# Two heads' score products issued in turn in different row tiles of TensorE, and two heads' value products in different column tiles

## The chip, the cores and the metric

One Trainium2 chip, eight cores. Each core computes 64 of the 512 output rows and reads all the weights; the cores don't talk to each other. The metric is the time of the slowest core in device microseconds, as the median of three runs. The engines of a core are TensorE (PE in the rows; PEld is its weight load), VectorE (DVE), ScalarE (ACT), GpSimd (POOL) and SyncE (SP), which issues the weight DMAs. They run side by side, each in the order of its own program, and wait for one another on semaphores.

## The reference, cut to what matters

One decoder layer: a mixer with 16 heads of width 64, a cross-attention into 256 memory tokens, and a gated feed-forward block, each followed by a layer norm.

```python
h = x @ w_in[l]                                  # queries, keys, values of all heads
fox_out = fox_attention(...)                     # 4 heads: softmax(q k^T / 8 + forget bias) v
diff_out = diff_attention(...)                   # 4 heads: two maps of width 32 each,
                                                 #   p0 - lam * p1, then v, then an rms norm
dil_out = dilated_mixture_attention(...)         # 8 heads: softmax(q k^T / 8 + bias) v
mix = jnp.concatenate([fox_out, diff_out, dil_out], axis=2).reshape(B, S, MIX_W) @ w_o[l]
x = layer_norm(ALPHA * x + mix, ...)
x = layer_norm(ALPHA * x + memory_cross_attention(x, mem, ...), ...)
x = layer_norm(ALPHA * x + conv_glu_ffn(x, ...), ...)
```

## The kernel before

A core works on `NQ` = 66 queries (its 64 rows and two before them for the convolution) against all 512 keys. Keys and queries lie transposed, two heads above each other: head `2k` in partitions 0 to 63 of tile `k`, head `2k+1` in partitions 64 to 127. A differential head's 64 rows are its two maps of 32.

**Products.** Products that must be exact to float32 are made of three: both operands are split into a rounded high part and a remainder (`q_hi`, `q_lo`, `k_hi`, `k_lo`, and `w_hi`, `w_lo` for the weights), and high by high, high by low and low by high are summed in PSUM. ScalarE rounds (`round_strip`), VectorE subtracts (`split_low`). The value products and the transposes take plain float32; each such product shows as two MATMUL records (a transpose shows as one).

**The attention stage.** The 16 heads are 16 steps, in the order of `ORDER`: steps 0, 1, 4, 5 are differential heads, steps 2, 3, 6, 7 forgetting heads and steps 8 to 15 dilated heads. Steps `2p` and `2p+1` are the two heads of one tile (pair `p`). Each step passes through five things:

- TensorE, `scores(s)` (L765): three products of 64 rows, 66 columns and 512 keys into PSUM bank 4 or 5 (three for each of its two maps of 32 rows, in a differential step; the code issues the first map's three, then the second's);
- VectorE adds the bias and takes the maximum (`score`, L1569, semaphore `scored`), ScalarE takes the exponential (`exps`, L1214, `exp_done`), VectorE divides (`norm`, L1579 or L1584, `normed`);
- TensorE, `turn(s)` (L780): four transposes into bank 6;
- ScalarE copies them out (`keep_probs`, L1221, `prob_t_ready`) to `prob_t`, which has two places;
- TensorE, `weigh_values(s)` (L799): four products of 128 rows (tokens), 64 columns (the head's width) and 66 queries, into partitions 0 to 63 or 64 to 127 of bank 7. VectorE copies a pair's result out (`keep_output`, `o_evac`).

**Slots.** The steps are woven into other TensorE work in 20 slots. Slots 0 to 15 each begin with half a unit of the key and value projections: 12 products (L689 for values, L671 for keys). Slots 16, 17 and 18 begin with three, two and one unit of the output projection (L732). After that a slot runs, in this order, `sum_squares` (L808, in slots 6 and 12), `weigh_values(s-1)`, `turn(s)` and `scores`. `turn_step` gives step 0 to 7 to slots 2 to 9 and step 8 to 15 to slots 12 to 19; `score_step` gives them to slots 0 to 7 and 10 to 17. VectorE and ScalarE run over the same slots. In its slot VectorE runs `low_keys` (slots 10, 12, 14, 16), `score` of the step that TensorE scored a slot ago, `norm` of the step to be turned, `keep_output` (odd steps), `make_bias`, and a `split_low`. ScalarE runs `exps`, `find_rms` (slots 6 and 12: `rms_scaled`, waited for by `turn(4)` and `turn(8)`), in odd slots a `round_strip` of a coming unit, then `keep_keys` or `keep_values`, then `keep_probs`. A `round_strip` in an odd slot waits until TensorE has used up the unit whose place it fills, which is the end of that slot's twelve products. In slots 16 to 19 both engines also split the weights ahead (`AHEAD_ACT`, `AHEAD_VEC`).

**Around it.** The projections ahead of the stage end at 73.8 us. After slot 19 the last output projection unit waits for VectorE's `keep_output(7)` (`last_o_hi`), then follow the first norm, the cross-attention to about 236 us, and eleven feed-forward groups. Weights come in units of 512 KB into 13 ring slots (17 and 21 later). A load waits for the split, or the use, of the unit whose slot it takes, and the loads stand in one row on SP. In the feed-forward part `down_pair` (L1091) multiplies in two column tiles in turn, in float32.

## Time and profile before

| | us |
|---|---|
| median of 3 runs (lowest, highest) | 341.11 (340.97, 341.51) |
| the profiled execution | 341.4 |
| its span, from the first to the last instruction of its slowest core, core 6 | 339.6 |
| spans of the eight cores | 335.9 to 339.6 |
| attention slots 0 to 19 in the span | 73.8 to 159.0 |
| TensorE busy over the span | 319.8 (94%) |

The profile is that of core 6. A MATMUL record's duration holds the way through the array, so that records overlap: what a product costs is the distance from its start to the next one's start. In a timeline a row is one instruction or a run of equal ones (x8: eight), with the start, and the time from the first one's start to the last one's end. Brackets at a row's end give idle time of the engine ahead of it and what ended it. A tile shape such as 64*66 is the stationary operand (rows * columns), and the next pair is the moving operand.

### The profile page before, as it was taken

The numbers are of one execution on the slowest core, as the hardware profiler recorded it, in microseconds if no ns is written. First come the engines' busy times: TensorE is split into PE (matmuls) and PEld (weight loads), VectorE is DVE, ScalarE is ACT, GpSimd is POOL, SyncE is SP. The second block draws the span as 40 slices with busy tenths as digits, with TensorE's granted clock in tenths as the row PEclk, the third lists the DMA queues.
The fourth block names the chain that finished last, engine by engine and source line by source line (L and its number), as shares of the span: only waits on it lengthen the run. The fifth ranks groups of instructions, "written<-read, shape, count | busy, mean of one in ns | idle before, by whom it ended". The sixth has DMA issues, their size and how long they took to land.

```text
span 339.6 us, 4723 instructions; the slowest of 8 cores (335.9 to 339.6 us)
## 1 busy us (share of the span) xinstructions
PE 319.8 (94%) x1703; PEld 215.3 (63%) x1703; DVE 202.2 (60%) x420; ACT 169.3 (50%) x311; POOL 30.8 (9%) x23
## 2 busy tenths in 40 slices
PE   6899999999999999999899999899999999989990
PEld 5676778566676777656569999776555444434430
DVE  2741332858579357579723448778779666555246
ACT  3643231856364244486215557573698566543240
POOL 0029804180000000000000000000000000000000
PEclk9799999999999999999999999999999999999996
DMA  7999967495100031377999940999999999999001
GB/s 177 318 252 360 333 213 241 103 307 175 47 0 2 0 124 65 124 257 245 303 317 362 323 179 10 325 306 326 322 303 347 318 331 341 347 309 345 33 3 31
DMA packets 21094, 74.91 MB, mean 221 GB/s; under 512 B 2373, under 2 KB 2501, under 8 KB 20685
## 3 DMA queue, kind: packets, MB, share of 16 engines
q1 hardware_dynamic: 20618, 71.43, 64.6%
q10 hardware_dynamic: 453, 3.17, 3.2%
q8 instruction: 14, 0.23, 0.3%
q14 instruction: 9, 0.07, 0.1%
HBM read 74.32 MB, written 0.27 MB: 220 GB/s over the span
## 4 chain that ended last, share of the span: by engine, by line
PE 69%; DMA 14%; DVE 8%; SPq 3%; issue 2%; POOL 1%; ACT 1%; DVEq 0%; ACTq 0%
PE ps L689 12%; PE ps L732 12%; DMA prob_rows<-stream 10%; PE ps L671 9%; PE ps L1065 7%; DMA tab_rows<-tables 4%; PE ps L924 4%; PE ps L765 4%; PE ps L1049 3%; PE ps L1091 3%; PE ps L984 2%; DVE w_lo L1447 2%; PE ps L799 2%; PE ps L935 2%; PE ps L968 2%
## 5 line engine op out<-in xcount | busy, mean ns | idle before, releaser
L1137 ACT ACTIVATE w_hi<-ring 128x1024 fp32r<-128x1024 f32 x42 | 43.5, 1055 | 34.2 <-PE ps L671 13.0
L1447 DVE TENSOR_TENSOR w_lo<-ring,w_hi 128x1024 fp32r<-128x1024 f32 x33 | 40.7, 1257 | 9.1 <-ACT w_hi L1137 8.6
L671 PE MATMUL ps<-x_hi,w_hi 128*128 128x512 f32 x64 | 26.9, 420 | 3.6 <-DVE x_lo L1465 2.8
L1214 ACT ACTIVATE prob_rows<-prob_rows,neg_max 66x512 f32<-66x512 f32 x20 | 14.4, 722 | 23.1 <-DVE neg_max L1569 23.1
L689 PE MATMUL ps<-w_hi,x_hi 128*128 128x512 f32 x64 | 25.9, 405 | 0.0
L671 PE MATMUL ps<-x_hi,w_lo 128*128 128x512 f32 x64 | 25.8, 403 | 0.0
L671 PE MATMUL ps<-x_lo,w_hi 128*128 128x512 f32 x64 | 25.7, 402 | 0.0
L689 PE MATMUL ps<-w_lo,x_hi 128*128 128x512 f32 x64 | 25.0, 391 | 0.0
L689 PE MATMUL ps<-w_hi,x_lo 128*128 128x512 f32 x64 | 24.9, 390 | 0.0
L610 POOL TENSOR_TENSOR w_lo<-ring,w_hi 128x1024 fp32r<-128x1024 f32 x9 | 21.4, 2403 | 23.8 <-ACT w_hi L1137 23.8
L1381 ACT ACTIVATE bias_rows<-ps,cols 128x64 f32<-128x64 f32 x44 | 15.0, 402 | 16.1 <-PE ps L1076 16.1
L1498 DVE TENSOR_TENSOR k_lo<-ps,k_hi 128x512 fp32r<-128x512 f32 x8 | 5.5, 692 | 26.7 <-ACT k_hi L1143 26.7
L1569 DVE CUSTOM_DVE_ANT_0 prob_rows<-ps,bias_rows 66x512 f32<-66x512 f32 x20 | 13.4, 682 | 11.6 <-issue 11.3
L671 PEld LDWEIGHTS ps<-x_hi,w_hi 128*128 128x128 f32 x64 | 12.5, 195 | 10.7 <-issue 3.2
L1091 PE MATMUL ps<-ring,mem_q_flat 128*64 128x512 f32 x56 | 17.3, 602 | 0.0
L1800 DVE SCALAR_TENSOR_TENSOR bias_rows<-ps,cols,bias_rows 128x64 f32<-128x64 f32 x44 | 10.4, 277 | 10.7 <-ACT bias_rows L1381 10.7
L1447 DVE TENSOR_TENSOR w_lo_more<-ring,w_hi_more 128x1024 fp32r<-128x1024 f32 x11 | 13.3, 1220 | 4.7 <-ACT w_hi_more L1137 4.7
L1065 PE MATMUL ps<-w_hi,in_hi 128*66 128x512 f32 x34 | 16.0, 470 | 0.0
L1049 PE MATMUL ps<-ring,tab_rows 128*66 128x512 f32 x32 | 15.3, 602 | 0.0
L689 PEld LDWEIGHTS ps<-w_hi,x_hi 128*128 128x128 f32 x64 | 12.0, 188 | 5.3 <-issue 2.9
L1447 DVE TENSOR_TENSOR w_lo_last<-ring,w_hi_last 128x1024 fp32r<-128x1024 f32 x12 | 14.5, 1221 | 1.0 <-ACT w_hi_last L1137 1.0
L671 PEld LDWEIGHTS ps<-x_hi,w_lo 128*128 128x128 f32 x64 | 12.4, 194 | 2.8
(243 smaller groups left out, 718.5 us busy)
## 6 DMA issues: line engine op xcount, KB each, us to landing
ring<-stream SPq DMA_DIRECT2D x95, 512.0 KB, 11.8
extra<-stream SPq DMA_DIRECT2D x19, 512.0 KB, 14.8
prob_rows<-stream SPq DMA_DIRECT2D x8, 512.0 KB, 15.3
forget_rows<-stream SPq DMA_DIRECT2D x6, 512.0 KB, 15.9
x_raw<-x_window SPq DMA_DIRECT2D x8, 256.0 KB, 7.5
ring<-stream SPq DMA_DIRECT2D x4, 256.0 KB, 6.8
mem_t<-mem_cols ACTq DMA_DIRECT2D x1, 1024.0 KB, 11.7
mem_tok<-mem_rows ACTq DMA_DIRECT2D x1, 1024.0 KB, 16.1
```

The lines of the kernel that those rows point to most:

```text
L610: pool.tensor_tensor(part(False, n), slot(u), part(True, n).bitcast(F32), ALU.subtract).then_inc(part_lo_pool, 1)
L671: mm = pe.matmul(ps[:, bank, :], w[:, rows], x[:, k, :], start=(k == 0 and t == 0), stop=(k == KT - 1 and t == 2))
L689: mm = pe.matmul(ps[:, tok, :], x[:, 2 * q + k, ts], w[:, cs], start=(q == 0 and k == 0 and t == 0), stop=(q == 3 and k == 1 and t == 2))
L732: mm = pe.matmul(ps[0:width, banks[h], :], x[:, n, 0:width], w[:, cs], start=(n == 0 and t == 0 and fresh), stop=(n == KT - 1 and t == 2))
L765: mm = pe.matmul(ps[0:NQ, S_BANK[m], :], q[rows, kt, :], k[rows, kt, :], start=(t == 0), stop=(t == 2))
L1049: mm = pe.matmul(ps[0:NQ, UP_BANKS[i % 2], :], x1[:, k, 0:NQ], slot(u)[:, cs], start=(k == 0), stop=(k == KT - 1))
L1065: mm = pe.matmul(ps[0:NQ, UP_BANKS[i % 2], :], x[:, k, 0:NQ], w[:, cs], start=(k == 0 and t == 0), stop=(k == KT - 1 and t == 2))
L1091: mm = pe.matmul(ps[OWN * j:OWN * (j + 1), DOWN_BANKS[h], :], gated[:, i + j, :], slot(u)[:, cs], start=(i == 0), stop=(i == FT - 2), skip ...
L1137: act.activation(part(True, n), slot(u), ACT.Copy).then_inc(part_hi, 1)
L1214: act.activation(row, row, ACT.Exp, bias=neg_max[:, m:m + 1], scale=-1.0, accum_out=den[:, m:m + 1]).then_inc(exp_done, 1)
L1381: ins = act.activation(conv[:, i % 2, j, :], ps[:, UP_T_BANKS[g][i % 2], j % 2 * NQ + HALO:(j % 2 + 1) * NQ], ACT.Identity, bias=col(COL_C ...
L1447: vec.tensor_tensor(part(False, n), slot(u), part(True, n).bitcast(F32), ALU.subtract)\
```

## The change

`scores` now takes two maps: the two of a differential step, or the one each of two heads of a pair, and issues their products in turn (high by high of both, then high by low of both, and so on). So the forgetting and dilated heads are scored in pairs, in the even step's slot: the blocks of slots 3, 7, 11, 13, 15 and 17 move into slots 2, 6, 10, 12, 14 and 16. `weigh_values` takes two steps and issues their products in turn; it runs in the even steps' slots for the two steps before, so the blocks of slots 3, 5, 7, 9, 13, 15 and 17 move one slot on and join the next. Steps 14 and 15 stay single. Each semaphore is raised once, by as much as before, at the last product of the block. The numbers of products, VectorE's, ScalarE's and SP's programs are as before.

```diff
-            def scores(s):
-                head = ORDER[s]
+            def scores(maps):
...
+                s = MAPS[maps[0]][0]
...
-                for j, m in enumerate(MAPS_OF[s]):
-                    b = last_before(S_BANK, m)
-                    if b is not None:
-                        pe.wait_ge(scored, b + 1)
-                    d = HD // 2 if is_diff(s) else HD
-                    r = (head % 2) * HD + j * d
-                    rows, kt = slice(r, r + d), head // 2
-                    for t, (q, k) in enumerate([(q_hi, k_hi), (q_hi, k_lo), (q_lo, k_hi)]):
+                b = last_before(S_BANK, maps[1])
+                if b is not None:
+                    pe.wait_ge(scored, b + 1)
+                d = HD // 2 if is_diff(s) else HD
+                for t, (q, k) in enumerate([(q_hi, k_hi), (q_hi, k_lo), (q_lo, k_hi)]):
+                    for m in maps:
+                        head = ORDER[MAPS[m][0]]
+                        r = (head % 2) * HD + MAPS[m][1] * d
+                        rows, kt = slice(r, r + d), head // 2
                         mm = pe.matmul(ps[0:NQ, S_BANK[m], :], q[rows, kt, :], k[rows, kt, :], start=(t == 0),
                                        stop=(t == 2))
-                    mm.then_inc(scores_done, 1)
+                mm.then_inc(scores_done, 2)
...
-            def weigh_values(s):
+            def weigh_values(steps):
...
                 for t in range(TT):
-                    mm = pe.matmul(ps[r:r + HD, O_BANK[p], 0:NQ], v_tok[:, t, head * HD:(head + 1) * HD],
-                                   prob_t[:, s % 2, t, :], start=(t == 0), stop=(t == TT - 1))
-                mm.then_inc(pv_done, 1)
+                    for s in steps:
+                        head = ORDER[s]
+                        r = (head % 2) * HD
+                        mm = pe.matmul(ps[r:r + HD, O_BANK[p], 0:NQ], v_tok[:, t, head * HD:(head + 1) * HD],
+                                       prob_t[:, s % 2, t, :], start=(t == 0), stop=(t == TT - 1))
+                mm.then_inc(pv_done, len(steps))
...
-                    if s >= 1:
-                        weigh_values(s - 1)
+                    if s >= 2 and s % 2 == 0:
+                        weigh_values((s - 2, s - 1))
+                    elif s == HEADS - 1:
+                        weigh_values((s - 1,))
                     turn(s)
-                if score_step(slot_n) is not None:
-                    scores(score_step(slot_n))
+                s = score_step(slot_n)
+                if s is not None and (is_diff(s) or s % 2 == 0):
+                    scores((MAPS_OF[s][0], MAPS_OF[s][0] + 1))
```

TensorE at the end of slot 3, before: the value products of step 0 (L799), the turning of step 1 (L780), the scores of step 3 (L765), and slot 4's first product. A row is the line, the operation, the names and the size of the result, with the semaphores that it waits for.

```order
L689 MATMUL ps<-w_hi,x_lo 128x512
L799 MATMUL ps<-prob_t,v_tok 64x66 [waits v_evac_act,v_evac_vec,k_evac,prob_t_ready]
L799 MATMUL ps<-prob_t,v_tok 64x66 x3
L780 MATMUL ps<-ident,prob_rows 128x66 [waits normed,prob_t_ready]
L780 MATMUL ps<-ident,prob_rows 128x66 x3
L765 MATMUL ps<-k_hi,q_hi 66x512 [waits scored]
L765 MATMUL ps<-k_lo,q_hi 66x512
L765 MATMUL ps<-k_hi,q_lo 66x512
L689 MATMUL ps<-w_hi,x_hi 128x512 [waits part_lo_pool]
```

The same place now, with the turning at L785:

```order
L689 MATMUL ps<-w_hi,x_lo 128x512
L785 MATMUL ps<-ident,prob_rows 128x66 [waits normed,prob_t_ready]
L785 MATMUL ps<-ident,prob_rows 128x66 x3
L689 MATMUL ps<-w_hi,x_hi 128x512 [waits part_lo_pool]
L689 MATMUL ps<-w_lo,x_hi 128x512
```

Both the value products and the scores have left this slot; only the turning stands between the two half units.

TensorE at the end of slot 4 now, where the value products of steps 0 and 1 (L810) stand together and a differential step's two maps are scored in turn (L770):

```order
L689 MATMUL ps<-w_hi,x_lo 128x512
L810 MATMUL ps<-prob_t,v_tok 64x66 [waits v_evac_act,v_evac_vec,k_evac,prob_t_ready]
L810 MATMUL ps<-prob_t,v_tok 64x66 x7
L785 MATMUL ps<-ident,prob_rows 128x66 [waits normed,prob_t_ready]
L785 MATMUL ps<-ident,prob_rows 128x66 x3
L770 MATMUL ps<-k_hi,q_hi 66x512 [waits scored]
L770 MATMUL ps<-k_hi,q_hi 66x512
L770 MATMUL ps<-k_lo,q_hi 66x512 x2
L770 MATMUL ps<-k_hi,q_lo 66x512 x2
L689 MATMUL ps<-w_hi,x_hi 128x512
```

Before, four value products (of step 1 alone) stood there, and the six score products went map by map.

TensorE from slot 11 to the turning in slot 12, now: no scores between the two half units any more, and behind slot 12's twelve products the block in which `turn(8)` waits for `normed` and `rms_scaled`.

```order
L671 MATMUL ps<-x_hi,w_lo 128x512
L819 MATMUL ps<-sq,head_ones 128x66 [waits squared,prob_t_ready,ones_made]
L810 MATMUL ps<-prob_t,v_tok 64x66 [waits o_evac,prob_t_ready]
L810 MATMUL ps<-prob_t,v_tok 64x66 x7
L785 MATMUL ps<-ident,prob_rows 128x66 [waits normed,rms_scaled,prob_t_ready]
L785 MATMUL ps<-ident,prob_rows 128x66 x3
L770 MATMUL ps<-k_hi,q_hi 66x512 [waits scored,k_evac]
L770 MATMUL ps<-k_hi,q_hi 66x512
L770 MATMUL ps<-k_lo,q_hi 66x512 x2
L770 MATMUL ps<-k_hi,q_lo 66x512 x2
```

The waits of `turn(8)` are the same as before; what stands ahead of it has become shorter by slot 11's scores.

## Rows read from the trace of the kernel before

**Rows 1.** The page, part 1: busy time and share of the span.

```profile
PE 319.8 (94%) x1703; PEld 215.3 (63%) x1703; DVE 202.2 (60%) x420; ACT 169.3 (50%) x311; POOL 30.8 (9%) x23
```

**Rows 2.** Busy time by stretch: stretch, length, engines, PEclk, DMA share, GB/s.

```profile
81.50:141.50 60.00, 59.93 (x338) 42.69 (x338) 38.53 (x94) 25.97 (x57) 0.00 (x0) 1.00 0.15 54
141.50:159.00 17.50, 16.71 (x105) 10.00 (x104) 15.22 (x32) 13.45 (x21) 0.00 (x0) 1.00 0.57 207
159.00:200.00 41.00, 40.12 (x294) 33.69 (x295) 19.13 (x38) 15.55 (x39) 0.00 (x0) 1.00 0.99 322
200.00:209.00 9.00, 9.00 (x82) 9.00 (x81) 5.66 (x17) 6.60 (x17) 0.00 (x0) 1.00 0.02 5
240.00:290.00 50.00, 50.00 (x216) 24.62 (x215) 36.35 (x75) 36.14 (x62) 0.00 (x0) 1.00 1.00 326
```

**Rows 3.** Timeline of TensorE, end of slot 3: start, length, instruction.

```profile
85.75 0.68 PE L799 MATMUL ps<-prob_t,v_tok 128*64 128x66 f32 x8
86.36 0.47 PE L780 MATMUL ps<-ident,prob_rows 66*128 66x66 f32 x4
86.76 0.45 PE L765 MATMUL ps<-k_hi,q_hi 64*66 64x512 f32 x1
...
87.61 0.50 PE L689 MATMUL ps<-w_hi,x_hi 128*128 128x512 f32 x1
```

**Rows 4.** Timeline of TensorE, slot 8 to 9, where no scores follow the turning.

```profile
110.61 0.46 PE L780 MATMUL ps<-ident,prob_rows 66*128 66x66 f32 x4
110.88 0.48 PE L671 MATMUL ps<-x_hi,w_hi 128*128 128x512 f32 x1
```

**Rows 5.** Timeline of TensorE, scores of differential step 0 at the end of slot 0.

```profile
73.81 0.45 PE L765 MATMUL ps<-k_hi,q_hi 32*66 32x512 f32 x2
...
74.66 0.50 PE L689 MATMUL ps<-w_hi,x_hi 128*128 128x512 f32 x1
```

**Rows 6.** Timeline of TensorE, the first two products of `down_pair`, in two column tiles.

```profile
306.25 0.64 PE L1091 MATMUL ps<-extra,mem_q_flat 128*64 128x512 f32 x1
...
306.26 0.64 PE L1091 MATMUL ps<-ring,mem_q_flat 128*64 128x512 f32 x1
```

**Rows 7.** The chain that ended last: start, time in it, records of a line.

```profile
251.35 1.72 PE ps L1049 x4
...
306.32 1.87 PE ps L1091 x8
```

**Rows 8.** Timeline of all engines, from slot 7's last product to slot 8's first.

```profile
104.85 0.39 PE L689 MATMUL ps<-w_hi,x_lo 128*128 128x512 f32 x1
...
105.34 1.06 ACT L1137 ACTIVATE w_hi<-ring 128x1024 fp32r<-128x1024 f32 x1 [1.35 <-PE ps L689]
...
106.30 1.07 ACT L1148 ACTIVATE v_tok<-ps 128x512 f32<-128x512 f32 x2
...
107.05 0.50 PE L671 MATMUL ps<-x_hi,w_hi 128*128 128x512 f32 x1
```

**Rows 9.** Timeline of all engines, from slot 11's last product to the turning in slot 12.

```profile
121.07 0.39 PE L671 MATMUL ps<-x_hi,w_lo 128*128 128x512 f32 x1
...
122.22 0.50 PE L671 MATMUL ps<-x_hi,w_hi 128*128 128x512 f32 x1
...
125.09 0.18 ACT L1214 ACTIVATION_READ_ACCUMULATOR prob_rows<-prob_rows,neg_max 66x1 f32 x1
...
125.45 0.32 ACT L1231 ACTIVATE sq<-ps,eps 128x66 f32<-128x66 f32 x1 [0.17 <-PE ps L808]
...
125.95 0.47 PE L780 MATMUL ps<-ident,prob_rows 66*128 66x66 f32 x4
```

**Rows 10.** Timeline: slot 15's last product, VectorE in slot 18, the last output projection unit.

```profile
139.42 0.39 PE L671 MATMUL ps<-x_hi,w_lo 128*128 128x512 f32 x1
...
152.73 0.69 DVE L1569 CUSTOM_DVE_ANT_0 prob_rows<-ps,bias_rows 66x512 f32<-66x512 f32 x1 [0.76 <-issue]
...
159.01 0.45 PE L732 MATMUL ps<-w_hi,in_hi 128*66 128x512 f32 x1 [0.32 <-DVE in_hi L1595]
```

More of the change, by code:

```diff
@@ L782, in turn @@
                 mm.then_inc(turned, 1)
-            def weigh_values(s):
-                head, p = ORDER[s], s // 2
-                pe.wait_ge(prob_t_ready, s + 1)
-                if s % 2 == 0:
+            def weigh_values(steps):
+                p = steps[0] // 2
+                pe.wait_ge(prob_t_ready, steps[-1] + 1)
+                if steps[0] % 2 == 0:
                     b = last_before(O_BANK, p)
@@ L792, in weigh_values @@
                         pe.wait_ge(k_evac, 8 if p else 4)
[L793 to L797 removed]
+                if steps[0] in (0, STEPS_A):
+                    pe.wait_ge(v_evac_act, 2 * (steps[0] // STEPS_A) + 2)
+                    pe.wait_ge(v_evac_vec, 2 * (steps[0] // STEPS_A) + 2)
                 for t in range(TT):
[L799 to L801 removed]
+                    for s in steps:
[4 more added lines that the diff above has]
+                mm.then_inc(pv_done, len(steps))
             def sum_squares(p):
```

6 lines of the change are left out of this document (1 added, 5 removed).

## The prediction

> **What bounds the kernel now.** I read the busy shares first, then the stretches, then the timelines of the places that the change touches, and last the chain. TensorE is busy for 319.8 of 339.6 us [rows 1]. Over the attention slots it is busy for 59.9 of 60 us at full clock, while VectorE has 38.5, ScalarE 26.0 and the DMA engines a share of 0.15 [rows 2]: up to slot 15 every us that TensorE's row of instructions gets shorter is worth up to a us. From 141.5 to 159 us VectorE has 15.2 of 17.5 us [rows 2], so there TensorE stands beside an engine that is nearly as full. Then TensorE is full to 209 us. In the feed-forward part the DMA engines have a share of 1.00 too [rows 2], and I come back to that.
>
> **What a block costs.** Slot 3 shows all three blocks: value products from 85.75 to 86.36 (0.61), turning to 86.76 (0.40), scores to 87.61 (0.85) [rows 3]. Where a turning has no scores behind it, the next product starts 0.27 after it, not 1.25 [rows 4]. A score block taken away is thus worth 1.25 - 0.27 = 0.98, a value block 0.61.
>
> **What a joined block costs.** Scores: a differential step already puts six products into two row tiles of 32, map after map in the code. Both maps' first products start at 73.81, and the next unit starts at 74.66 [rows 5]: six products in 0.85, as long as three of 64 rows. So two heads in row tiles of 64 should cost 0.85 together, nothing more, and the differential blocks have nothing left to gain from the new order. The ends would be 0 and another three products, 0.85 at most. I take 0.
>
> The Trainium skill ("TensorE: Matmul & The Clock Gate", Part 3) has matmuls start and end strictly in program order. By that rule the old order would have kept the maps from overlapping, and the four differential blocks would get shorter as well; rows 5 speak against it, since the second map's first product starts with the first map's.
>
> Values: no row shows two column tiles with 66 columns moving. The nearest is `down_pair`, 512 columns: two products in two tiles start at 306.25 and 306.26 [rows 6], and eight records in two tiles take 1.87, where four in the whole array take 1.72 [rows 7]. That is an overlap of nearly two in float32. With 66 columns eight records take 0.61, 0.076 each. A joined block of sixteen costs between 0 and 0.61 more than eight; the loads and starts of a second tile come 0.01 apart in rows 6, so I take 0.05.
>
> The Trainium skill ("TensorEngine Tiling (Array Packing)", Instruction Overhead) says that a matmul has a fixed cost of about 60 cycles and that a tiling factor should not be taken from a dimension that is already small. No row here shows whether two tiles share that cost; by the rule the joined value blocks would give back their whole 0.61, which is rival B.
>
> **The sum, slot by slot.** New waits first. The joined scores wait for `scored` of the pair before, a step later than now. But `turn` stands ahead of them in the same slot and waits for a `norm` that VectorE runs behind that very `score`, so this wait is empty. The even value blocks wait for the same `prob_t_ready` as now, and for an older `o_evac`. `keep_output` runs in odd slots and finds its pair done in the slot before, as now. `prob_t` has two places, and both are read before `turn` of the next step is even issued.
>
> - Slots 3 to 6: scores of slot 3 (0.98) and the value blocks of slots 3 and 5 (0.61 each) go: 2.20.
> - Slot 7: scores and values, 1.59, go from TensorE, but the next unit needs bank 0, which ScalarE must empty first. Slot 7's last product starts at 104.85; `round_strip` starts at 105.34, the two copies of `v_tok` at 106.30 and take 1.07 together, so the first ends near 106.84, against slot 8's start at 107.05 [rows 8]. Today that is covered by the very blocks that go. The distance of 2.20 can shrink to about 2.05: 0.15 of 1.59 arrives.
> - Slot 9: the value block, 0.61.
> - Slot 11: scores, 0.98. But `turn(8)` in slot 12 waits for ScalarE's logarithm (`rms_scaled`), which stands behind `exps(9)`; that stands behind `score(9)`, `low_keys(5)`, `keep_keys(5)` and a `round_strip` that starts when slot 11 ends. `exps(9)` ends at 125.27, 4.20 after slot 11's last product, and the logarithm takes 0.32 more; the turning starts 4.88 after it today [rows 9] and can't before about 4.60. So 0.28 of 0.98 arrives, and the rest, 0.7, is a new wait ahead of L785.
> - Slot 13: scores and values, 1.59.
>
> That is 2.20 + 0.15 + 0.61 + 0.28 + 1.59 = 4.83 us at slot 15's last product (139.42 now).
>
> - Slots 15 to 19: TensorE loses 1.59 in slot 15 and 1.59 in slot 17. But from slot 15's last product on a row of work on the other engines sets the time: `round_strip`, `keep_keys(7)`, `low_keys(7)`, `score(13)`, then four roundings and their splits, and so on to `keep_output(7)`, for which the last unit waits (159.01, [rows 10]). It hardly knows how fast TensorE is; it waits for TensorE once, 0.76 ahead of `score(15)` [rows 10], and those scores will now come a slot earlier. So of 19.59 us (139.42 to 159.01) I take off 0.76.
>
> Together 5.59. The joined value blocks of slots 4, 6, 8 and 14 lie on the path, 4 x 0.05 = 0.20; slot 12's hides in the wait for the logarithm, and those of slots 16 and 18 beside VectorE. Saved: **5.4 us**.
>
> **What becomes of it.** Behind 159 us the DMA engines are full to 200 us, then idle (share 0.02) to 209 [rows 2], because every ring slot is taken: the weights there are ahead of TensorE. What loads next waits for VectorE's splits, and these for TensorE. The full stretch behind it starts earlier by what TensorE is early, and in it TensorE is full as well (50.0 of 50 us from 240 to 290, [rows 2]). I see no fixed point that would give the gain back, and put the price of one at 1 to 2 us at most.
>
> The profiled execution took 341.4, 0.3 over the median of 341.1; the sum is a difference within the span, so I take it off the median: 341.1 - 5.4 = **335.7 us**.
>
> **The rivals.**
>
> A, the forecast: both tilings overlap, the waits of slots 7, 12 and 16 to 19 bind. 335.7.
>
> B: the value products of 66 columns don't overlap in two column tiles. For it: their cost of 0.076 each is not set by 512 columns, as in rows 6 and 7. Then four blocks on the path cost 0.61 more each, against the 0.05 taken: 4 x 0.56 = 2.24. 337.9.
>
> C: more arrives than I think. Without the waits, six score blocks and seven value blocks are 6 x 0.98 + 7 x 0.61 = 10.2, which is 330.9; rows 8 to 10 speak against most of it. If the differential blocks do get shorter, by 0.6 each, 2.4 more is saved: 333.3, against rows 5. I put C at 333.
>
> D: part of the shift is lost to the full DMA engines, because the weights for slots 16 to 19 are released by VectorE, 4.8 and not 5.6 us earlier, or because the stream of the feed-forward part doesn't start as much earlier: 1 to 2 us, 337.2.
>
> E, slower: issued in turn, products in different row tiles hinder each other (each weight load waits for the other tile's product), where map after map they don't. Then a score block of six costs 6 products one after another. Three cost 0.85, so up to 0.85 more; of the ten blocks nine lie on the path. It decides from 5.4 / 9 = 0.6 per block: 9 x 0.85 - 5.4 = 2.2 slower, 343.3, and 2.2 more if the values don't overlap either. Against it stands `down_pair`, which is written in turn and overlaps [rows 6].
>
> F: the change doesn't do what it says, or nearly all is given back: 341.
>
> **How the numbers follow.** A 0.62, B 0.15, D 0.09, C 0.05, E 0.06, F 0.03. The time is A's, 335.7. The range for 8 in 10 takes in A with its own uncertainty (1 us each way, for the two waits that I placed to some 0.3 us and for the pair's cost), B and D: 334.3 to 338.6. It leaves out C's larger part, E and F. What can be told from no change is about 0.2% (0.7 us): faster by more, A to D and a little less, 0.90; within, 0.04; slower, 0.06.
>
> **What would show each step.** In the profile of the changed kernel: score records of 64 rows in pairs with equal starts, and 0.85 from the first to the next unit (else E). Sixteen value records in 0.61 to 0.7 (else B, at 1.2). Differential blocks at 0.85 as now. Slot 8's first product some 2.05 after slot 7's last, and an idle time of TensorE there, ended by ScalarE's `v_tok`, of 1.4. An idle time of about 0.7 ahead of `turn(8)`, ended by ScalarE. In slots 16 to 19 TensorE waiting for ScalarE's `prob_t` or VectorE's `prob_rows`, and VectorE without a break. TensorE's busy time in the stage lower by up to 10 us, and more idle time in its place. The last unit of the output projection at 153.4 to 153.8. From there to the end of the span 180.4 to 180.8, as now (180.6), if D is wrong. I would be wrong most of all if a wait that I called empty isn't, which would show as TensorE waiting for `scored` ahead of L770, or if the DMA engines turn out to have the last word behind 209 us.

## The result, and the profile after

| | before | changed |
|---|---|---|
| median of device times (runs on one chip), us | 341.31 (4) | 337.25 (4) |
| ratio, with its 95% interval | | 0.9865 (0.9838 to 0.9893) |
| span of the slowest core, us | 339.6 (core 6) | 336.0 (core 0) |
| mean of the eight cores' spans, us | 337.4 | 332.1 |

The change saves 4.1 us by the medians, 4.6 by the ratio. Forecast were 5.4 and 335.7. The medians here and below are of all executions, the ratios of the fast ones alone, since an occasional execution takes some per cent longer, mostly with a lower clock on the cores of one die. The mean span falls by 5.3, the slowest by 3.6; most of this gap has one cause, and it is the story of this case.

The page of the changed kernel: its first line, the busy times, and the granted clock in 40 slices.

```profile
span 336.0 us, 4719 instructions; the slowest of 8 cores (329.7 to 336.0 us)
...
PE 312.0 (93%) x1703; PEld 211.5 (63%) x1703; DVE 204.7 (61%) x420; ACT 169.2 (50%) x311; POOL 33.8 (10%) x23
...
PEclk9999999999999999996999999999999999999997
```

TensorE's busy time is 7.8 us lower (core 0) than in [rows 1] (core 6), and the 6 in the PEclk line is new: in one slice, 151 to 160 us, the clock wasn't whole. The same stretches as in [rows 2], on core 0:

```profile
81.50:141.50 60.00, 57.70 (x377) 42.57 (x375) 43.19 (x104) 28.36 (x64) 0.00 (x0) 1.00 0.16 55
141.50:159.00 17.50, 14.52 (x89) 8.93 (x87) 14.29 (x29) 11.99 (x18) 0.00 (x0) 0.80 0.87 273
159.00:200.00 41.00, 40.13 (x303) 34.23 (x302) 18.06 (x38) 16.78 (x41) 0.00 (x0) 1.00 0.89 292
...
240.00:290.00 50.00, 50.00 (x213) 24.14 (x212) 35.92 (x72) 36.68 (x62) 0.00 (x0) 1.00 1.01 333
```

Against [rows 2], TensorE now has 2.3 us of idle time up to 141.5, and 3.0 instead of 0.8 in the 17.5 us behind it, in which its granted clock was 0.80 of full. In the DMA-bound stretches behind, TensorE is as full as before (40.13 of 41 us, 50.00 of 50); the loads of 159 to 200 us begin earlier now (share 0.87 against 0.57 in the stretch ahead, 0.89 against 0.99 in it). The second stretch again, on three cores of the same execution:

```profile
core 1: us, PE busy (x) PEld busy (x) DVE busy (x) ACT busy (x) POOL busy (x), PEclk, DMA share, GB/s
141.50:159.00 17.50, 13.60 (x98) 8.71 (x96) 16.61 (x41) 9.95 (x19) 0.00 (x0) 1.00 0.95 296
...
core 3: us, PE busy (x) PEld busy (x) DVE busy (x) ACT busy (x) POOL busy (x), PEclk, DMA share, GB/s
141.50:159.00 17.50, 13.65 (x93) 9.09 (x92) 15.19 (x41) 10.36 (x19) 0.00 (x0) 0.90 0.92 301
```

Cores 1, 2, 4 and 6 kept the full clock, cores 3, 5 and 7 had 0.90, core 0 had 0.80. Before, all eight had 1.00 there.

**Marks that don't depend on the core.** Cores differ in when their first scores start (72.4 to 75.8 us here) and in how long the rest takes behind the last unit of the output projection (178.4 to 179.8; before 178.3 to 180.6); no row here shows why. Between these two the eight cores of the kernel before are alike to 0.1 us, and those of the changed kernel up to slot 15, so I compare kernels by three marks, counted from the core's first score product: slot 8's first product, slot 15's last product, and the start of the last output projection unit. The distance between the last two I call the tail.

| us after the first scores | slot 8 | slot 15's last | last unit | tail |
|---|---|---|---|---|
| before, all cores | 33.25 | 65.63 | 85.22 | 19.59 |
| changed, four cores at clock 1.00 | 30.65 | 60.18 | 78.88 | 18.70 |
| changed, cores 3, 5, 7 | 30.65 | 60.2 | 80.1 to 80.4 | 19.86 to 20.20 |
| changed, core 0 | 30.63 | 60.14 | 81.15 | 21.01 |

So 5.45 us arrive at slot 15's last product on every core. Four cores save 6.34 in all, core 0, which also began last, 4.07. The time of the slowest core is what counts.

**Up to slot 15.** TensorE on core 0, slots 2 to 4 (start, length, instruction). First the joined scores in slot 2, then the turning alone in slot 3, then the joined values in slot 4:

```profile
83.93 0.45 PE L770 MATMUL ps<-k_hi,q_hi 64*66 64x512 f32 x2
...
84.78 0.50 PE L689 MATMUL ps<-w_hi,x_hi 128*128 128x512 f32 x1
...
87.40 0.40 PE L689 MATMUL ps<-w_hi,x_lo 128*128 128x512 f32 x1
87.63 0.41 PE L785 MATMUL ps<-ident,prob_rows 66*128 66x66 f32 x4
87.84 0.48 PE L689 MATMUL ps<-w_hi,x_hi 128*128 128x512 f32 x1
...
90.75 0.69 PE L810 MATMUL ps<-prob_t,v_tok 128*64 128x66 f32 x16
91.37 0.46 PE L785 MATMUL ps<-ident,prob_rows 66*128 66x66 f32 x4
91.77 0.45 PE L770 MATMUL ps<-k_hi,q_hi 32*66 32x512 f32 x2
...
92.61 0.50 PE L689 MATMUL ps<-w_hi,x_hi 128*128 128x512 f32 x1
```

The six score products of two heads, whose first two start together, take 0.85 (83.93 to 84.78), as three did in [rows 3]. Sixteen value records take 0.62 (90.75 to 91.37), as eight did. The differential block still takes 0.84. Slot 3 now has only its turning: 0.44 from the last product to the next (87.40 to 87.84). Before it was 2.18, since the product ahead of [rows 3] started at 85.43:

```profile
85.43 0.39 PE L689 MATMUL ps<-w_hi,x_lo 128*128 128x512 f32 x1
```

That is 1.74 saved where 1.59 was forecast. A turning between two products of the full array costs 0.23 + 0.21; behind value products it starts 0.61 after them, and those start 0.32 after the last product.

The two places where a wait was foreseen, on core 0, in the timeline of all engines (the rows that matter): slot 7 to 8, and slot 11 to the turning in slot 12.

```profile
104.23 0.39 PE L689 MATMUL ps<-w_hi,x_lo 128*128 128x512 f32 x1
...
104.72 1.06 ACT L1151 ACTIVATE w_hi<-ring 128x1024 fp32r<-128x1024 f32 x1 [1.35 <-PE ps L689]
...
105.68 1.07 ACT L1162 ACTIVATE v_tok<-ps 128x512 f32<-128x512 f32 x2
...
106.41 0.47 PE L671 MATMUL ps<-x_hi,w_hi 128*128 128x512 f32 x1 [1.53 <-ACT v_tok L1162]
...
122.86 0.69 PE L810 MATMUL ps<-prob_t,v_tok 128*64 128x66 f32 x16
...
124.15 0.44 PE L785 MATMUL ps<-ident,prob_rows 66*128 66x66 f32 x4 [0.61 <-ACT sq L1245]
```

Slot 8 starts 2.18 after slot 7's last product, 2.20 in [rows 8]: of the work taken from slot 7 nearly nothing arrived. The turning in slot 12 waits 0.61 for ScalarE, where 0.7 was forecast.

**The tail.** TensorE on core 0, slots 17 to 19:

```profile
145.95 0.43 PE L785 MATMUL ps<-ident,prob_rows 66*128 66x66 f32 x4 [0.47 <-DVE prob_rows L1593]
...
148.28 0.69 PE L810 MATMUL ps<-prob_t,v_tok 128*64 128x66 f32 x16 [0.40 <-ACT prob_t L1235]
149.81 0.43 PE L785 MATMUL ps<-ident,prob_rows 66*128 66x66 f32 x4 [0.84 <-DVE prob_rows L1593]
151.20 1.14 PE L810 MATMUL ps<-prob_t,v_tok 128*64 128x66 f32 x8 [0.95 <-ACT prob_t L1235]
...
156.93 0.63 PE L732 MATMUL ps<-w_hi,in_hi 128*66 128x512 f32 x1 [0.32 <-DVE in_hi L1609]
```

and core 1, the same place:

```profile
144.97 0.69 PE L810 MATMUL ps<-prob_t,v_tok 128*64 128x66 f32 x16 [0.44 <-ACT prob_t L1235]
146.50 0.44 PE L785 MATMUL ps<-ident,prob_rows 66*128 66x66 f32 x4 [0.84 <-DVE prob_rows L1593]
147.89 0.68 PE L810 MATMUL ps<-prob_t,v_tok 128*64 128x66 f32 x8 [0.95 <-ACT prob_t L1235]
...
151.30 0.45 PE L732 MATMUL ps<-w_hi,in_hi 128*66 128x512 f32 x1 [0.33 <-DVE in_hi L1609]
```

Both cores have nearly the same idle times: four within 5.7 us, of 0.47, 0.40 (0.44 on core 1), 0.84 and 0.95, ended by VectorE's `prob_rows` and ScalarE's `prob_t`. Behind the last of them the same eight value records take 1.14 on core 0 and 0.68 on core 1, and the last unit comes 5.73 after them on core 0 and 3.41 on core 1. The granted clock of core 0, by windows:

```profile
141.50:150.50 9.00, 7.04 (x52) 3.92 (x50) 8.15 (x15) 8.12 (x13) 0.00 (x0) 1.00 0.82 272
150.50:151.20 0.70, 0.00 (x0) 0.00 (x1) 0.67 (x3) 0.70 (x3) 0.00 (x0) 0.52 0.31 53
151.20:156.90 5.70, 5.41 (x26) 3.54 (x26) 3.39 (x9) 3.17 (x4) 0.00 (x0) 0.50 0.98 301
157.40:159.00 1.60, 1.60 (x11) 1.17 (x9) 1.60 (x3) 0.00 (x0) 0.00 (x0) 1.00 1.02 300
```

The clock is whole to 150.5, falls to its lower level, 1.2 GHz, in the idle time of 0.95, and is back at 2.4 GHz at 157.4. The products in between lie on the path to the last unit and cost 2.3 us more. On every core of these traces whose clock falls here, in this execution and in those below, it falls in the last of the idle times or less than 1.7 us behind it.

### The profile page after: what moved, and what is told of

Its sections match the earlier page's. It is cut to its first block, busy times and chain, and to the rows that moved or that the text cites. A ratio compares the mean times of both kernels' runs of the same rounds, so it can differ in the third digit from the quotient of the medians.

```text
span 336.0 us, 4719 instructions; the slowest of 8 cores (329.7 to 336.0 us)
## 1 busy us (share of the span) xinstructions
PE 312.0 (93%) x1703; PEld 211.5 (63%) x1703; DVE 204.7 (61%) x420; ACT 169.2 (50%) x311; POOL 33.8 (10%) x23
## 4 chain that ended last, share of the span: by engine, by line
PE 68%; DMA 11%; DVE 11%; issue 5%; ACT 3%; SPq 0%; DVEq 0%; ACTq 0%
PE ps L671 13%; PE ps L689 12%; DMA prob_rows<-stream 9%; PE ps L732 9%; PE ps L1079 7%; DVE w_lo L1461 4%; PE ps L938 4%; PE ps L1063 3%; PE ps L1105 3%; PE ps L998 3%; PE ps L949 2%; PE ps L770 2%; DMA x_raw<-x_window 2%; PE ps L982 2%; PE ps L810 1%
## 5 line engine op out<-in xcount | busy, mean ns | idle before, releaser
L1461 DVE TENSOR_TENSOR w_lo<-ring,w_hi 128x1024 fp32r<-128x1024 f32 x33 | 43.2, 1330 | 9.1 <-ACT w_hi L1151 8.6
L610 POOL TENSOR_TENSOR w_lo<-ring,w_hi 128x1024 fp32r<-128x1024 f32 x9 | 22.5, 2516 | 18.7 <-ACT w_hi L1151 18.7
```

Source lines behind the costliest of these rows:

```text
L610: pool.tensor_tensor(part(False, n), slot(u), part(True, n).bitcast(F32), ALU.subtract).then_inc(part_lo_pool, 1)
L1461: vec.tensor_tensor(part(False, n), slot(u), part(True, n).bitcast(F32), ALU.subtract)\
```

## The experiments

My theory after the result had three parts: what the two tilings save is as forecast and adds up; the tail is VectorE's and ScalarE's row of work; and the idle times that the change leaves in it let the clock fall on some cores, which costs 1.2 to 2.3 us where it happens. Rivals: one of the two tilings is worth nothing; the order in turn matters, not the joining; the slow cores have another cause than the idle times.

### The changed kernel again, and each half alone

> The changed kernel once more, beside the three others. From the first profile: slot 15's last product 60.2 us after the first scores (65.6 before), on all cores alike; then 18.7 us to the last output projection unit on cores whose TensorE keeps its full clock, and 19.9 to 21.0 on those where the granted clock falls in slots 17 to 19. Which cores those are should change from run to run; if the rival holds (these cores are slow for a reason of their own, such as a late start of their loads), the same cores would be late again and with them the distance up to slot 15. Time 4 to 5 us under the kernel before.

> Only the scores are joined; the value blocks stand one head each, as before. Theory (a removed score block is worth 0.98, slot 7's nothing because of ScalarE's copy, slot 11's 0.3 because of the logarithm): slots 3, 7, 11, 13 give 0.98 + 0.15 + 0.3 + 0.98 = 2.4 us up to slot 15's last product (63.2 after the first scores), and about 3.2 at the last output projection unit. Rival (every removed block counts, so 4 x 0.98): 3.9 at slot 15's last product. TensorE waits less in slots 17 to 19 than in the changed kernel, since it has 0.61 more to do in slots 15 and 17: clock 1.00. Time 3.2 us under before.

Scores joined, values as before:

```diff
-                    if s >= 2 and s % 2 == 0:
-                        weigh_values((s - 2, s - 1))
-                    elif s == HEADS - 1:
+                    if s >= 1:
                         weigh_values((s - 1,))
```

> Only the value products are joined; the scores stand as before. Theory (sixteen records in two column tiles cost as much as eight): slots 3, 5, 9 and 13 give 4 x 0.61 = 2.4 us, slot 7 0.15: 2.6 up to slot 15's last product (63.0 after the first scores), little more behind it: time 2.6 us under before. Rival (66 columns don't overlap, a joined block costs 1.22): nothing, within 0.5 us of before; the first profile already speaks against it (0.62 for sixteen).

Values joined, `scores` and its call as before:

```diff
-                s = score_step(slot_n)
-                if s is not None and (is_diff(s) or s % 2 == 0):
-                    scores((MAPS_OF[s][0], MAPS_OF[s][0] + 1))
+                if score_step(slot_n) is not None:
+                    scores(score_step(slot_n))
```

> Blocks joined as in the changed kernel, but inside a block all products of one head (or map) come first, then all of the other's. Theory (what counts is that the two heads stand in one block; the engine brings the second tile's products forward by itself, as the differential blocks of the kernel before show for row tiles): score blocks 0.85 and value blocks 0.62, time within 0.3 us of the changed kernel. Rival 1 (the order counts for column tiles, for which no row showed it): value blocks 1.2, four of them on the path, 2.4 us slower than the changed kernel. Rival 2 (it counts for both): score blocks of 64 rows 1.6 as well, slower than before.

Joined as in the changed kernel, but one head after the other inside a block:

```diff
-                for t, (q, k) in enumerate([(q_hi, k_hi), (q_hi, k_lo), (q_lo, k_hi)]):
-                    for m in maps:
+                for m in maps:
+                    for t, (q, k) in enumerate([(q_hi, k_hi), (q_hi, k_lo), (q_lo, k_hi)]):
...
-                for t in range(TT):
-                    for s in steps:
+                for s in steps:
+                    for t in range(TT):
```

Measured, five rounds on one chip (before 344.48 there):

| | device us | ratio (95%) | slot 15's last | tail, at clock 1.00 | tail where it fell |
|---|---|---|---|---|---|
| again | 338.68 | 0.9845 (0.9798 to 0.9892) | 60.18 | 18.70, five cores | 20.15 to 20.21, three |
| scores_only | 340.21 | 0.9864 (0.9819 to 0.9909) | 63.12 | 18.70, seven | 20.16, one |
| values_only | 339.38 | 0.9864 (0.9821 to 0.9906) | 62.45 | 18.70, eight | none |
| not_in_turn | 339.84 | 0.9872 (0.9834 to 0.9911) | 61.44 | 18.7, two | 19.8 to 20.2, six |

The device times of this table can't be told from one another; the marks can, as they repeat to 0.1 us. The scores alone save 2.51 at slot 15's last product, the values alone 3.18, both together 5.45 of the sum of 5.69. Neither is worth nothing. For the scores this is what was expected (2.4); for the values 2.6 was, and little more behind slot 15, where in fact another 0.9 came. The values alone lose no core to the clock, the scores alone one, where none was expected, both three to five in the three profiled executions. Which cores it hits changes: on the chip of this table cores 1, 2 and 3 in again, core 0 alone in scores_only. So it is not a property of a core.

The tail of 18.70 needs only one of the halves, which corrects the reason that the prediction gave for it. VectorE's `score(15)`, ahead of which it idled for 0.76 before [rows 10], follows its splits without a break in the changed kernel (core 1) and with the values alone joined as well (values_only, core 0), though there the scores of step 15 stay in slot 17:

```profile
145.07 0.68 DVE L1583 CUSTOM_DVE_ANT_0 prob_rows<-ps,bias_rows 66x512 f32<-66x512 f32 x1
...
147.90 0.68 DVE L1577 CUSTOM_DVE_ANT_0 prob_rows<-ps,bias_rows 66x512 f32<-66x512 f32 x1
```

It is enough that TensorE reaches those scores sooner, by whichever blocks have gone.

The kernel that doesn't issue in turn separates the two tilings. Its value blocks came out neither as the theory had them (0.62) nor as the rival did (1.2). TensorE on its core 0, at a joined score block and at a joined value block:

```profile
84.80 0.46 PE L770 MATMUL ps<-k_hi,q_hi 64*66 64x512 f32 x2
...
85.66 0.50 PE L689 MATMUL ps<-w_hi,x_hi 128*128 128x512 f32 x1
...
91.70 0.97 PE L810 MATMUL ps<-prob_t,v_tok 128*64 128x66 f32 x16
92.60 0.47 PE L785 MATMUL ps<-ident,prob_rows 66*128 66x66 f32 x4
```

Sixteen value records take 0.90 one head after the other, 0.62 in turn; with four such blocks on the path that is 4 x 0.28 = 1.1 of the 1.26 by which slot 15's last product comes later. The score products still start in pairs, though the code issues one head's three ahead of the other's, and six take 0.86. For the scores the joining saves, and the order within the block gives nothing; for the values the order is worth 0.28 of the 0.60 that joining saves per pair.

### Is it the idle time that lowers the clock?

> The changed kernel with products of no use (identity by identity, 128 columns, 0.112 us each, into the free bank 3) in the four places where TensorE idles in slots 17 to 19: 4 ahead of turn(13), 3 ahead of the value products of steps 12 and 13, 7 ahead of turn(14), 8 ahead of the value products of step 14, 2.5 us in all. Theory (the granted clock falls to its lower level on some cores because TensorE idles there): clock 1.00 on all eight cores in slots 16 to 19, and 18.7 to 18.9 us from slot 15's last product to the last output projection unit on every core, where the changed kernel has 20.2 to 21.0 on three or four of eight. Rival (the clock falls by itself or by power, or by the column tiles): as many cores with a low clock as before, and up to 0.3 us later. Time: 1 us or so under the changed kernel, as the slowest core counts.

```diff
+FILL_TURN = {13: 4, 14: 7}
+FILL_VALUES = {14: 3, 15: 8}
...
-            def warm_up(times):
+            def warm_up(times, bank=7):
                 for _ in range(times):
-                    pe.matmul(ps[:, 7, 0:P], ident[:, :], ident[:, :], start=True, stop=True)
+                    pe.matmul(ps[:, bank, 0:P], ident[:, :], ident[:, :], start=True, stop=True)
...
+                    warm_up(FILL_VALUES.get(s, 0), 3)
                     if s >= 2 and s % 2 == 0:
                         weigh_values((s - 2, s - 1))
                     elif s == HEADS - 1:
                         weigh_values((s - 1,))
+                    warm_up(FILL_TURN.get(s, 0), 3)
                     turn(s)
```

Measured: 336.73 us, ratio 0.9878 (0.9837 to 0.992); the kernel before took 340.53 on this chip, on which filled, tail_undone, values_first and copies_filled all ran. The clock is 1.00 on all eight cores, but the last unit comes at 80.72 to 80.82, a tail of 20.53 to 20.60. The fill was twice what the idle time holds, because each product of the identity is two records, 16 for eight products (timeline of core 0):

```profile
148.69 2.00 PE L699 MATMUL ps<-ident 128*128 128x128 f32 x16
```

22 products are 44 records, 0.12 us apart, so 5.3 us went into 2.7 us of idle time; TensorE became the row that sets the tail. It shows that the clock holds on all cores when TensorE is kept busy, not that this pays. Half of it loses nothing by the marks:

> As filled, with 2, 1, 3 and 4 products of no use in place of 4, 3, 7 and 8: a float32 product is two records of 0.112 us, so filled had put in 4.9 us where 2.5 were meant, and paid for it with 1.9 behind slot 15 on every core, at clock 1.00 everywhere. Theory (idling brings the clock down; filling exactly what is idle costs nothing): clock 1.00 on all eight cores and 18.7 to 18.9 from slot 15's last product to the last unit on each, 78.9 to 79.1 after the first scores. Rival (short idling isn't the cause, and filled kept its clock only because it had much more than the idle time to do): clock falls on several cores again, 20.2 there.

```diff
-FILL_TURN = {13: 4, 14: 7}
-FILL_VALUES = {14: 3, 15: 8}
+FILL_TURN = {13: 2, 14: 3}
+FILL_VALUES = {14: 1, 15: 4}
```

Measured: 337.59 us, ratio 0.9818 (0.9779 to 0.9857), on a chip on which the kernel before took 343.39. All eight cores have a clock of 1.00 and a tail of 18.69 to 18.70, the last unit at 78.85 to 78.93. Its slowest core (3) in the stretch in question, and the value products of step 14 there:

```profile
141.50:159.00 17.50, 16.05 (x119) 11.51 (x118) 16.61 (x42) 11.69 (x21) 0.00 (x0) 1.00 0.89 287
...
149.62 0.68 PE L812 MATMUL ps<-prob_t,v_tok 128*64 128x66 f32 x8
```

Ten products whose result nothing reads (2.4 us) take away the whole loss of the slow cores and cost the others nothing. That settles the third part of the theory: nothing else of these cores was changed. The device times alone would not show it, since the interval overlaps those of the changed kernel (0.9838 to 0.9893 in the first result).

The other variants bear it out. The clock stays whole on every core where TensorE's idle times in these slots are small (half_filled 0.21; tail_undone and the kernel before 0.48; values_only 0.94 in one piece), falls on one core with 0.41 and 0.95 (scores_only), and on three or more with three or four idle times of 0.4 to 0.95. The number of cores does not follow the sum, though: copies_first below has 2.2 us and loses all eight.

### Is the tail the other engines' row?

> As the changed kernel up to slot 14; in slots 14 to 17 scores stand one step each again, and in slots 15 to 19 the value products. That puts back 3.2 us of TensorE work. Theory (from slot 15's last product on, VectorE and ScalarE set the time): that product at 60.2 us after the first scores as in the changed kernel, then 19.6 as in the kernel before and not 18.7 + 3.2 = 21.9, so 0.9 lost for 3.2 put back, and no fall of the clock, since TensorE hardly idles: 79.8 on all cores at the last unit, against 78.9 on the undisturbed cores and 80.4 to 81.2 on the others of the changed kernel. The time should thus be the same as the changed kernel's or up to 0.5 us better. Rival (TensorE sets the time there too): 21 us or more, 2 us slower.

Scores of steps 12 to 15 and values from step 10 on as before the change, the rest as changed:

```diff
-                    if s >= 2 and s % 2 == 0:
+                    if s >= 11:
+                        weigh_values((s - 1,))
+                    elif s >= 2 and s % 2 == 0:
                         weigh_values((s - 2, s - 1))
...
-                if s is not None and (is_diff(s) or s % 2 == 0):
+                if s is not None and s >= 12:
+                    scores_alone(s)
+                elif s is not None and (is_diff(s) or s % 2 == 0):
```

Measured: 336.01 us, ratio 0.9855 (0.9811 to 0.9898). Slot 15's last product at 60.20, tail 19.59 to 19.60, clock 1.00 on all cores; the last unit at 79.80. With 3.2 us more of TensorE's work in slots 15 to 19 the tail is only 0.9 longer, and just as long as in the kernel before: it is not TensorE's row, but for the one wait of VectorE for the scores of step 15, which is back. It also gives back the clock: its last unit comes at 79.80 on every core, that of the changed kernel at 78.88 to 81.15, 79.7 on the mean. Joining the blocks of the tail gains 0.9 on the cores that keep the clock and loses up to 1.4 on the others.

### Taking away the waits of slots 8 and 12

> The changed kernel with one pair of ScalarE's instructions swapped in slot 7: the copies of v_tok come ahead of the rounding of a weight unit. Theory (slot 8's first product waits for ScalarE's copy of bank 0, which stands behind a rounding of 1.06): slot 7's last product to slot 8's first 1.1 instead of 2.1 us, slot 8 starts at 29.65 after the first scores (30.65), slot 15's last product at 59.2 (60.2), and the same tail, so 1.0 us under the changed kernel on each core. Rival (something else is as late there, as VectorE's copies or the split of the unit): less than 0.3.

ScalarE copies the values out ahead of its rounding, in slot 7:

```diff
                 if slot_n % 2 == 1 and slot_n < HALVES:
+                    if slot_n == HALVES // 2 - 1:
+                        keep_values(1)
                     round_strip(GROUP_B + PARTS + slot_n // 2)
                     if slot_n >= HALVES // 2:
                         keep_keys(slot_n // 2)
-                    elif slot_n == HALVES // 2 - 1:
-                        keep_values(1)
```

Measured: 336.49 us, ratio 0.9862 (0.9826 to 0.9897). Slot 8's first product at 29.66, 0.99 earlier, and slot 15's last at 59.20, 0.98 earlier. On core 0:

```profile
101.27 0.39 PE L689 MATMUL ps<-w_hi,x_lo 128*128 128x512 f32 x1
...
101.70 1.09 ACT L1162 ACTIVATE v_tok<-ps 128x512 f32<-128x512 f32 x2 [1.30 <-PE ps L689]
...
102.44 0.47 PE L671 MATMUL ps<-x_hi,w_hi 128*128 128x512 f32 x1 [0.53 <-ACT v_tok L1162]
```

The distance is 1.17 instead of 2.18, and TensorE still waits for `v_tok`: slot 8's start was held by that copy. The tail was 18.70 on three cores and 19.96 to 20.20 on five.

> As copies_filled without the products of no use. There slot 15's last product came at 58.5, as expected (58.6), but 20.5 stood behind it, for the doubled fill. Theory: 58.5, then 18.2 on cores with the full clock, 76.7; TensorE idles more than in the changed kernel in slots 16 to 19, so the clock falls on at least as many cores, 19.7 to 20.5 there, 78.2 to 79.0. Rival (the row of work behind slot 15 is bound by VectorE's total, so that sooner copies don't shorten it): 18.7 behind slot 15.

The same for all odd slots, keys too:

```diff
-                    round_strip(GROUP_B + PARTS + slot_n // 2)
                     if slot_n >= HALVES // 2:
                         keep_keys(slot_n // 2)
                     elif slot_n == HALVES // 2 - 1:
                         keep_values(1)
+                    round_strip(GROUP_B + PARTS + slot_n // 2)
```

Measured: 336.21 us, ratio 0.9781 (0.9744 to 0.9817). Slot 15's last product at 58.49: the wait in slot 12 has gone too. But the clock fell on all eight cores, with tails of 19.53 to 19.55 on six and 20.35 on two. Core 0, behind the idle times:

```profile
144.46 0.44 PE L785 MATMUL ps<-ident,prob_rows 66*128 66x66 f32 x4 [0.84 <-DVE prob_rows L1593]
145.84 1.14 PE L810 MATMUL ps<-prob_t,v_tok 128*64 128x66 f32 x8 [0.95 <-ACT prob_t L1235]
```

> As filled, and in all odd slots from 7 on ScalarE copies PSUM out (v_tok, k_hi) ahead of the rounding. Theory: slot 8 starts 1.0 sooner; the wait of 0.6 ahead of turn(8) goes, since exps(9) and the logarithm come 1.0 sooner; the row of work behind slot 15 gets 0.5 shorter (low_keys(7) sooner, but the split behind it still waits for the rounding). Slot 15's last product at 58.6, 18.2 behind it, the last unit at 76.8 on all cores: 2.1 us under the changed kernel's undisturbed cores and 3.5 to 4.4 under its others. Rival (the later roundings make VectorE's splits late in turn): no more than values_first gives.

The edits of copies_first and of filled together. Measured: 334.19 us, ratio 0.9803 (0.977 to 0.9836), slot 15's last product at 58.49, clock 1.00 on all cores. The tail is 20.54 and not the expected 18.2, by the fill that was too large.

### Both together, with the fill that fits

> The copies to bfloat16 stand ahead of the rounding of the strips, and in slots 16 to 19 TensorE's idle time is filled with 8 float32 products of the identity (none ahead of the turning of step 13, 1 ahead of the value products of steps 12 and 13, 3 ahead of the turning of step 14, 4 ahead of its value products), some 1.8 us, which nothing reads. My theory: slot 15's last product stays at 58.5 us after the first scores; the value products of step 14 come some 14.6 us behind it, as on the cores of the unfilled kernel whose clock still held there; at the upper clock the rest is 3.4 us, so the last unit of the output projection comes at 76.5 to 76.6 on every core, with a granted clock of 1.00 on all. That is 2.3 us under the 78.87 of the half filled kernel without the moved copies, and the device time is 2.5 to 4 us under that of the changed kernel beside it. Rival: the tail is bound by VectorE's own sum and stays at 18.7, so that the last unit comes at 77.2 with the clock at 1.00; or the idle time that is left still lowers the clock on some cores, and their last unit comes at 78 or later.

```diff
+FILL_TURN = {13: 0, 14: 3}
+FILL_VALUES = {14: 1, 15: 4}
```

on top of copies_first, with the same `warm_up` calls. (What stands ahead of the rounding are the copies `v_tok` in float32 and `k_hi` in fp32r; none is in bfloat16.)

> The changed kernel unaltered, for its time on the same chip. Slot 8's first product at 30.65 and slot 15's last at 60.18 us after the first scores on every core; the last unit of the output projection at 78.87 on the cores whose granted clock holds at 1.00 behind slot 15, and at 80.0 to 81.2 on those where it falls to the lower level, which are some cores and not all. The device time is 0.980 to 0.989 of the kernel before.

| five rounds on one chip, before 343.06 | device us | ratio (95%) | slot 15's last | last unit, eight cores |
|---|---|---|---|---|
| copies_half_filled | 334.69 | 0.9754 (0.9703 to 0.9805) | 58.5 | 76.50 to 76.58 |
| again_2 | 338.98 | 0.9869 (0.9817 to 0.9922) | 60.2 | 78.9 on three, 79.9 to 80.5 on five |

TensorE on core 1 of copies_half_filled (L699 is the fill, L812 the values, L787 the turning):

```profile
145.00 0.39 PE L699 MATMUL ps<-ident 128*128 128x128 f32 x2
145.59 0.69 PE L812 MATMUL ps<-prob_t,v_tok 128*64 128x66 f32 x16 [0.21 <-ACT prob_t L1239]
146.21 0.94 PE L699 MATMUL ps<-ident 128*128 128x128 f32 x6
147.12 0.44 PE L787 MATMUL ps<-ident,prob_rows 66*128 66x66 f32 x4
147.39 1.11 PE L699 MATMUL ps<-ident 128*128 128x128 f32 x8
148.51 0.68 PE L812 MATMUL ps<-prob_t,v_tok 128*64 128x66 f32 x8
```

The tail is 18.03 to 18.05 on all cores at a clock of 1.00, not 18.7: with `keep_keys(7)` ahead of the rounding, VectorE's `score(13)` starts 3.15 behind slot 15's last product (core 1) and not 3.80 as in the changed kernel (core 1). Both parts came out as expected, and the kernel is 4.3 us below the changed one and 8.4 below the one before, on the same chip; the intervals of the two ratios don't overlap.

## Why the prediction was right, and where it was not

**The blocks.** A joined score block costs nothing more, a joined value block 0.01 more than a single one (0.62 against 0.61; 0.05 was taken). The differential blocks stayed at 0.84, so C's larger part falls, and B and E fall with the first two numbers. The prediction applied the rule of the Trainium skill ("TensorEngine Tiling (Array Packing)", Instruction Overhead) on already small dimensions to the 66 columns moving, which gives rival B; read so, the trace disagrees with it: 0.62 for sixteen records in turn, and 0.90 one head after the other, still less than 1.22.

**The sum up to slot 15.** The lead over the kernel before, by stretches (core 6 before, core 1 of the changed kernel, from the first products of the slots), against the terms of the sum less 0.05 for each joined value block on the path:

| slots | forecast | measured |
|---|---|---|
| 3 to 6 | 2.10 | 2.58 |
| 7 | 0.15 | 0.02 |
| 8 and 9 | 0.56 | 0.77 |
| 10 to 12 | 0.28 | 0.41 |
| 13 to 15's last product | 1.54 | 1.65 |
| together | 4.63 | 5.43 |

Three terms were mis-sized. A value block was put at 0.61, the distance to the turning; but when it goes, the turning also starts sooner behind the full-array product (0.23 instead of 0.32), and what follows starts 0.06 sooner behind the turning (0.21 instead of 0.27 where that is a full-array product). That gives 0.11 to 0.18 more in each of slots 3, 5, 9 and 13, 0.6 in all. The joined value blocks of slots 4, 6 and 8 were charged 0.05 each, and those slots together got 0.08 shorter instead. And of slot 7 0.02 arrived, not 0.15. The forecast let slot 8 start as soon as the first copy of `v_tok` ends (106.84). In both kernels it starts some 0.74 behind the start of the copies (106.30 to 107.05 in [rows 8], 105.68 to 106.41 now), and these start 1.45 behind slot 7's last product, so that 2.18 was the least to be had: the blocks and the copy ended within 0.02 of each other before. That the wait is there was right, and values_first shows its releaser. The logarithm's wait was nearly right, 0.61 against 0.7.

**The tail: the step that failed.** The last term, "So of 19.59 us (139.42 to 159.01) I take off 0.76", was right in size for cores that keep their clock: 18.70 measured, 18.83 forecast, and tail_undone shows that it is not TensorE's row. Its reason, that the scores come a slot earlier, is one of two: values_only has the same 18.70 without it. I foresaw the new idle times there, and called the row of work on the other engines one that "hardly knows how fast TensorE is". It knows it in one way that the step left out: the value products of steps 14 and 15, the turning between them and half a unit of the output projection stand on that row, and behind the idle times they ran at 1.2 GHz on four of eight cores. 19.86 to 21.01 instead of 18.83 took back what slots 3 to 15 gave beyond the forecast, and more: on core 0 the last unit came 4.07 earlier than before, not 5.4. half_filled shows the cause. The median of 337.25 lies 1.55 over the forecast. In the profiled execution the slowest core saved 0.8 more up to slot 15 and 2.2 less in its tail, 1.4 in all; the other three executions of the result left no trace. On the mean of the eight cores the last unit comes 5.54 earlier, close to the 5.4, but by two errors that cancel: 0.8 more up to slot 15, and 0.7 less in the tail.

**The rest.** Behind the last unit the cores take 178.4 to 179.8, before 178.3 to 180.6, so nothing was lost to the DMA engines: rival D falls, although the time ended near its 337.2. (The later traces scatter more, up to 182.8, but in each at least one core takes 178.3 or 178.4.) The forecast had no rival for what did happen. The time lies outside the 1 us that A was given and inside the range only by the width that B and D gave it, and that is luck. No wait for `scored` ahead of L770 shows.

What stays open is why the clock falls on some cores and not on others with the same idle times, and why on all eight in copies_first. Open too is why cores start their first scores late, at 72.0 to 77.6 us over all traces, which lifts one execution above another.

## What to carry to other kernels

When a change takes work from an engine that then waits for others, look at the granted clock of every core behind the new idle times before you count the gain: here 2.7 us of idle time in four pieces cost up to 2.3 us on the core that set the time, and ten empty products took it away. Size such a fill from the trace and below the idle time, as an oversized one becomes the bound itself (20.6 against 18.7). Where a block is taken away, count the starts of its neighbours with it, and where a wait takes its place, ask which instruction of the releasing engine could go first: exchanging a rounding and two copies was worth 1.0 us in slot 8 alone.

## What the runs showed of the hardware

- The granted clock fell to the lower level with idle times that were all shorter than 1 us: on three to five cores of the changed kernel (0.47, 0.40, 0.84 and 0.95 within 5.7 us), on all eight of copies_first (0.43, 0.84, 0.95), on one of scores_only (0.41, 0.95). On core 0 it was whole again 6.8 us later, and eight value records took 1.14 us in between instead of 0.68. The Trainium skill ("TensorE: Matmul & The Clock Gate", A second HAM failure mode) tells of short idle times between groups of matmuls that make the clock go back and forth; these traces agree in the kind of cause, with one fall and one rise here.
- Score products in different row tiles start in pairs even if one head's three stand ahead of the other's in the program (0.85 and 0.86 for six). By the strict program order of the Trainium skill ("TensorE: Matmul & The Clock Gate", Part 3) the second head's first product would start behind the first head's third; the trace disagrees. Value products in different column tiles do so only in part: sixteen records take 0.90 head after head, and 0.62 in turn.
- Four transposes between two products of the full array cost only 0.21 (0.44 from product to product, 0.23 of it the product's own); behind value products they cost 0.40 with scores behind them [rows 3].
- A float32 product of the 128 by 128 identity is two records, some 0.24 us.
